# A YOCO-style decode step: the product of gate and up on GpSimd, the selector and the first join earlier

### Which function is being tuned?

```python
def swiglu(x, w_gate, w_up, w_down):
    return (jax.nn.silu(x @ w_gate) * (x @ w_up)) @ w_down

h = h + swiglu(rmsnorm(h, norm_ffn[l]), ffn_w_gate[l], ffn_w_up[l], ffn_w_down[l])
kv = (rmsnorm(h, kv_norm) @ kv_w)        # after layer 0
```

### What was edited?

Three orders change and one step moves to another engine. `multiply` goes, unchanged in its two instructions and its waits, from the vector engine to GpSimd, where a loop over the items issues it for every seven-product up item: for layer 0 behind the first `few_tokens`, for layer 1 at the end of GpSimd's program. `join_first` of the next item goes ahead of `sums(third)`. `selector(sel_b, 3)` goes from behind layer 0's last down chunk to ahead of it.

```diff
@@ the vector engine: multiply is taken out
-        def multiply(it):
-            for mt in range(2):
-                dve.wait_ge(g_act, it.up + 2 * (it.j // 2) + mt + 1)
-                dve.wait_ge(free[1], 2 * it.use + mt + 3)
-                dve.tensor_tensor(ug[:, mt, :], ug[:, mt, :], sg[:, mt, :], ALU.mult).then_inc(v_up, 1)
-
@@ ffn, vector engine
                 if it.m is not None:
                     join_last(it)
-                    if it.j % 2:
-                        multiply(it)
@@
                 if ahead.m is not None:
                     sums_low(ahead)
+                if items[e + 1].m is not None:
+                    join_first(items[e + 1])
                 if third.m is not None:
                     sums(third)
                 if items[e + 1].m is not None:
-                    join_first(items[e + 1])
                     join_second(items[e + 1])
                 if e < 4:
                     operands_made(l, e)
             at = at_ffn[l]["down", LAST]
             if l == 0:
+                selector(sel_b, 3)
                 last_segment(at, 2)
             else:
                 segment(at, 2, residual, tail=False)
 
         spread_squares(1)
         ffn(0)
-        selector(sel_b, 3)
@@ GpSimd
         few_tokens(few_v, 0)
+        def multiply(it):
+            for mt in range(2):
+                pool.wait_ge(g_act, it.up + 2 * (it.j // 2) + mt + 1)
+                pool.wait_ge(free[1], 2 * it.use + mt + 3)
+                pool.tensor_tensor(ug[:, mt, :], ug[:, mt, :], sg[:, mt, :], ALU.mult).then_inc(v_up, 1)
+
+        def ffn(l):
+            for it in ffn_items(l):
+                if it.m is not None and it.j % 2:
+                    multiply(it)
+
+        ffn(0)
         pool.wait_ge(xn_ready, 3 * KT)
@@ GpSimd, behind the attention
+        ffn(1)
```

### What does the profiler show before the change?

One profiled execution on the slowest core, in us unless ns is written; L12 is line 12 of the kernel. 1 busy time (PEld: TensorE's weight loads), 2 busy tenths in 40 slices (PEclk: granted clock), 3 DMA queues, 4 the chain that ended last, 5 costly groups with the idle time before them and its releaser, 6 DMA issues.

```text
span 1581.8 us, 31230 instructions
## 1 busy us (share of the span) xinstructions
PE 1528.0 (97%) x12766; PEld 1439.3 (91%) x12766; DVE 1076.5 (68%) x1701; ACT 645.7 (41%) x1143; POOL 95.0 (6%) x155
## 2 busy tenths in 40 slices
PE   7999999999999999998999899998899999999998
PEld 6999999999999999997999756766699999999998
DVE  5338753368777878755256788977667968777952
ACT  6335221233333334334343667666453324333321
POOL 0000000000000000000000124544000000000000
PEclk9999999999999999999999999999999999999999
DMA  5247322322232323231224513104542222323232
GB/s 168 80 161 257 102 87 75 102 80 81 67 120 69 106 94 108 74 104 64 81 86 155 170 37 125 54 2 135 134 107 81 89 78 88 120 68 120 68 104 73
DMA packets 135821, 157.14 MB, mean 99 GB/s; under 512 B 11803, under 2 KB 119635, under 8 KB 135283
## 3 DMA queue, kind: packets, MB, share of 16 engines
q1 hardware_dynamic: 135618, 155.42, 31.1%
q10 hardware_dynamic: 80, 0.02, 0.0%
HBM read 149.58 MB, written 14.16 MB: 104 GB/s over the span
## 4 chain that ended last, share of the span: by engine, by line
PE 76%; DVE 14%; ACT 6%; issue 2%; POOL 0%; DMA 0%; DVEq 0%; SPq 0%; ACTq 0%
PE PS L718 39%; PE PS L748 11%; PE PS L949 11%; PE PS L1223 2%; PE PS L1140 2%; PE PS L1238 2%; DVE wlA L2257 1%; DVE wlB L2261 1%; ACT whA L1633 1%; PE PS L755 1%; PE PS L1195 1%; DVE wl L1954 1%; PE PS L1103 1%; DVE sums L2242 1%; DVE sums L2245 1%
## 5 line engine op out<-in xcount | busy, mean ns | idle before, releaser
L1460 ACT ACTIVATE wh<-raw 128x2048 fp32r<-128x2048 f32 (+2 forms) x90 | 143.4, 1593 | 194.2 <-PE PS L718 143.8
L1954 DVE TENSOR_TENSOR wl<-raw,wh 128x2048 fp32r<-128x2048 f32 (+2 forms) x90 | 170.2, 1891 | 70.9 <-ACT wh L1460 70.8
L2008 DVE TENSOR_TENSOR hT<-PS,hT 128x544 f32<-128x544 f32 (+1 forms) x104 | 75.2, 723 | 136.4 <-PE PS L718 135.8
L949 PE MATMUL PS<-opH,whA 128*128 128x272 f32 x512 | 148.7, 291 | 5.8 <-DVE sg L2270 3.0
L949 PE MATMUL PS<-opL,whA 128*128 128x272 f32 x512 | 148.1, 289 | 0.0
L949 PE MATMUL PS<-opH,wlA 128*128 128x272 f32 x512 | 147.8, 289 | 0.0
L748 PE MATMUL PS<-wh,act0h 128*128 128x256 f32 x448 | 129.6, 289 | 7.4 <-DVE sel_b L2091 7.4
L718 PE MATMUL PS<-act0h,wh 128*128 128x272 f32 x640 | 133.5, 290 | 0.4 <-DVE sg L2153 0.4
L718 PE MATMUL PS<-act0l,wh 128*128 128x272 f32 x640 | 132.3, 288 | 0.0
L718 PE MATMUL PS<-act0h,wl 128*128 128x272 f32 x640 | 132.3, 288 | 0.0
L748 PE MATMUL PS<-wl,act0h 128*128 128x256 f32 x448 | 127.0, 284 | 0.0
(11 more groups left out here) (403 smaller groups left out, 3926.9 us busy)
## 6 DMA issues: line engine op xcount, KB each, us to landing
raw<-in_ffn_w_gate SPq DMA_DIRECT2D x44, 512.0 KB
raw<-in_ffn_w_up SPq DMA_DIRECT2D x44, 512.0 KB
raw<-in_a_w_in SPq DMA_DIRECT2D x32, 512.0 KB
raw<-in_ffn_w_down SPq DMA_DIRECT2D x64, 256.0 KB
raw<-in_a_w_out SPq DMA_DIRECT2D x16, 512.0 KB
crows<-in_cache_kv_cmp SPq DMA_DIRECT2D x32, 256.0 KB, 2.9
cache<-in_state_kv_win SPq DMA_DIRECT2D x8, 1024.0 KB, 6.8
out_kv_win_sample<-in_state_kv_win SPq DMA_DIRECT2D x8, 1016.0 KB
```

What stands on the lines that cost most here:

```text
L949: mm = pe.matmul(PS[:, bank, 0:HALF], w, X[:, x, k, :], start=(k == 0 and not last and X is opH), stop=(k == 3 and last))
L1460: act.activation(wh[:, rs, 0:kn, :], raw[:, rs, 0:kn, :], ACT.Copy).then_inc(w_hi, 1)
L1954: dve.tensor_tensor(wl[:, rs, 0:kn, :], raw[:, rs, 0:kn, :], wh[:, rs, 0:kn, :].bitcast(F32), ALU.subtract).then_inc(w_ready, 1)
L2008: dve.tensor_tensor(h, psum_u(s, mt), h, ALU.add).then_inc(free[s], 1)
```

### How fast was the old version?

| | |
|---|---|
| median of 3 runs | 1587.46 us |
| lowest, highest | 1587.44, 1588.08 us |
| the profiled execution | 1583.63 us |
| its span, first to last instruction | 1581.8 us |
| mean granted TensorE clock | 0.993 |

### What was predicted before the run?

TensorE, busy 97% of the span, was taken as the bound. The selector's -8.1 us and +14.0 for the multiplies, with the join's gain already in them, made +5.9: 1593.4 us, range 1584.0 to 1601.0 us.

### Did it help?

The kernel needs nearly the same time, 0.35% more.

The changed kernel takes 1592.1 us (median of 8 runs) against 1587.45 us (8 runs): ratio 1.0035, 95% interval 1.0021 to 1.005. It is slower by 3.3 to 7.9 us. Its profiled execution took 1590.76 us, with a span of 1589.0 us, 7.2 us above the span before.

The account below looks back on a forecast made before the run.

Parts of the forecast that it names:

- Part 1, the selector: Layer 0's K/V projection: the early selector removes the stall and 1.5 us of low clock, less 0.7: gain 8.1 us.
- Part 2, the join: Last up chunk: `join_first` ahead of `sums` removes two stalls a layer, but alone gives about 0.2 us a layer.
- the ceiling of 5 us: TensorE's stalls on `join_first`, 4.9 us over both layers, limit what the second and third parts can win: 0.3%.
- w: Up item: time from `join_last` to the end of the weights' split; 6.94 us before, forecast 8.84 with the change.
- Part 3, which path: Up item: `join_last`, two multiplies, ScalarE, `sums_low`, `w_ready`, TensorE; the 5.44 us behind `first_out` don't shrink.
- Part 3, which items: Only up items whose next but one is a seven-product item delay TensorE: four a layer, 7.0 us a layer.
- Part 3, the price D: Duration of one multiply on GpSimd at 544 elements: taken as 1.2 us, between 1.10 and 1.31.
- Part 3, the clock: A TensorE stall of 3.6 us might lower its clock: 3 us at most, kept in the range only.
- No hold-up: Rival: GpSimd and the vector engine don't delay each other; sum -1.2 us, 1586.3 us, no change; chance 0.16.
- The multiplies cost the path no more: Rival: no more than on the vector engine, split at the old 6.94 us; 1579.0 us; chance 0.09.
- As much again: Rival: a second full input doubles a GpSimd multiply to 2.2 us; +21.9 us, 1609.4 us; chance 0.07.
- The selector brings nothing: Rival: something else is late in the K/V projection's first item, 7 us of gain gone; +13, 1600.5 us; chance 0.08.

Follow-up runs that it names:

- e4: The changed kernel, with the vector engine waiting for both GpSimd multiplies before it begins `blocks_low`; 1583.59 us, ratio 0.9996 to the kernel before.
- e9: The changed kernel, with only those multiplies on GpSimd whose next but one is a down item; 1572.95 us, ratio 0.9922 to the kernel before.
- e5: The changed kernel with the multiplies back on the vector engine, selector and `join_first` still moved; 1571.56 us, ratio 0.9918 to the kernel before.
- e10: e4 with the second input of each GpSimd multiply made a broadcast, which alters the result; one run, 1580.25 us beside 1584.28 for the kernel before.
- e1: The kernel before with only the selector moved ahead of layer 0's last down chunk; 1577.48 us, ratio 0.9954.
- e6: The changed kernel with the weights' split put first in up items on the vector engine and ScalarE; 1573.17 us, ratio 0.9924 to the kernel before.
- e7: e5 with the order of e6, the multiplies on the vector engine; 1569.4 us, ratio 0.9898 to the kernel before.
- e3: The kernel before with only the multiplies moved to GpSimd; 1604.23 us, ratio 1.0131.

### Why the prediction came out as it did

The time, 1592.1 against 1593.4 us forecast, and the sign are right. The terms are not all right: what part 2 gains and what part 3 costs were both taken too small, and they have opposite signs.

- **Part 1, the selector: right.** Forecast -8.1 us, with a wait of 0.7 us on `part_bl`; measured -8.5 by the stages, with a wait of 0.5. The rest of the item runs at full clock, as this window of the changed kernel shows against the earlier trace rows:

```profile
727.20:733.00 5.80, 5.80 (x52) 5.80 (x50) 5.41 (x6) 4.75 (x6) 2.09 (x2) 1.00 0.02 4
```

- **Part 2, the join: mis-sized, about 0.2 us a layer forecast, 2.25 measured.** The step that failed is the ceiling of 5 us on what the removed stalls are worth, with the next limit right behind them. I read the matmuls' waits only the earlier trace rows, 4.9 us in four; the weight loads wait 8.0 us in ten. And I carried the old w of 6.94 over as a fixed number, though the same move makes the vector engine's chain shorter, by some 0.3 us for each item. The end of chunk 4 is paced by that chain, as I said, but the pace itself changed.
- **Part 3, which path: right.** Two multiplies, ScalarE, the split, TensorE. The 5.44 us behind `first_out` came out as 5.44. With D at its measured 1.35 us, 6.44 + 2D is 9.14; the trace has 9.13. Without hold-up 5.55 + 2D is 8.25; e4 has 8.29. `sums_low` began 6.16 us behind `join_last` where 5.9 was named, which is the same error in D.
- **Part 3, which items: right.** e9 shows that the pairs ahead of down items cost nothing. But each layer has five stalls, not four: the fifth item of chunk 4 waits 0.65 us as well.
- **Part 3, the price D: mis-sized.** I took 1.2 us and gave 1.10 to 1.31 as the ends; it is 1.35. The ends came from instructions with a broadcast input, and the rival that named this difference took it as a doubling (2.2 us) instead of as something in between. Eight pairs at 0.30 us more are 2.4 us. The Trainium skill (GPSIMD Engine Reference, Performance versus the Vector engine) has 4497 ns for 2048 elements; the estimate in proportion was 1.19 us at 544, and the runs show 1.35, so the measurement decides.
- **Part 3, the clock: left out of the sum, 4.5 us.** I held a stall of 3.6 us for a possible loss and put at most 3 us in the range. Windows of the changed kernel behind the stalls of 3.37 us (the columns as above):

```profile
654.80:656.00 1.20, 1.12 (x7) 1.12 (x7) 1.17 (x3) 0.00 (x0) 0.00 (x0) 0.74 0.05 14
656.00:658.00 2.00, 2.00 (x10) 2.00 (x10) 1.38 (x3) 0.46 (x1) 0.00 (x0) 0.50 0.77 255
658.00:660.00 2.00, 2.00 (x15) 2.00 (x14) 0.83 (x1) 1.97 (x4) 0.00 (x0) 0.80 0.02 7
1506.50:1512.00 5.50, 5.49 (x24) 5.49 (x25) 3.67 (x5) 2.43 (x4) 0.00 (x0) 0.50 0.29 95
1512.00:1513.00 1.00, 1.00 (x9) 1.00 (x9) 0.04 (x1) 0.00 (x0) 0.00 (x0) 0.93 0.00 0
```

Each window's length times what the clock lacks of 1 gives 0.3 + 1.0 + 0.4 = 1.7 us in layer 0 and 2.75 + 0.07 = 2.8 us in layer 1. That is why layer 1 pays 10.57 us for the same stalls for which layer 0 pays 9.58. Waits of the weight loads, 19.8 less e5's 3.9, and the clock's 4.5 make 20.4 us, where the stages show 20.15. The same sum for e4 is 9.5 + 3.4 = 12.9, where the stages show 12.73.

Together: the join came out 4.1 us better than forecast, the multiplies 5.75 worse (20.15 for 14.4), the selector 0.4 better, which makes +7.2 for +5.9 in the span (D and clock alone would give 6.9 for the 5.75; where the 1.1 us went, the traces don't tell); the ratio puts it at +3.3 to +7.9. That the total lies so close to the forecast is in good part luck: an error of 4.1 us in part 2 hid most of the 5.75 in part 3.

**The rivals.** "No hold-up" is refuted by e4: apart, the pair takes 2.67 us, together 3.51. "The multiplies cost the path no more" needed D below 0.83; it is 1.35. (0.83 is where my sum is zero; a gain of 3.2 us, what a measurement can tell, would have needed w below 7.7 and D below 0.63.) "As much again" is refuted by the 0.26 us between e10 and e4. "The selector brings nothing" by e1.

**What stays open.** Why the attention stage, which no edit touches, is 2.2 to 4.3 us longer than before in e1, e5, e6, e7, e9 and e10, and not in the changed kernel. In e1, e5 and e7 a stretch at the lower clock is longer; for the others the cause isn't known. No run was aimed at it.

### What carries over to other kernels?

An instruction moved to an idle engine is free only where nobody on the critical path waits for its result: ask who waits for it, and count its duration there, hold-up of the other engine included, before counting what its old engine wins. If the path can be cut by order, cut that first: putting the weights' split ahead of the product brought the cost of the multiplies on GpSimd from 20 to 3.4 us, and with that order too they were best left on the vector engine. Read the waits of TensorE's weight loads beside those of its matmuls; here they were the ones that summed to the time gained and lost.

### What did the runs show of the hardware?

- GpSimd takes 1.35 us for a multiply of 128x544 with two full inputs and 1.09 with a broadcast second one; the vector engine takes 0.72.
- The hold-up works both ways. In the changed kernel a vector subtraction that takes 1.22 us alone took 2.26 beside a pair of multiplies, and the pair 3.67 instead of 2.67. From the vector engine's timeline:

```profile
436.38 2.26 DVE L1954 TENSOR_TENSOR wl<-raw,wh 128x1024 fp32r<-128x1024 f32 x1 [0.33 <-ACT wh L1460]
```

From GpSimd's:

```profile
436.21 3.67 POOL L2701 TENSOR_TENSOR ug<-ug,sg 128x544 f32<-128x544 f32 x2 [412.43 <-DVE ug L2288]
```

- TensorE's clock went to 0.50 (1.2 GHz) with all four stalls of 3.37 and 2.51 us (the changed kernel, e4), with two of the seven of 1.83 and 1.84 us in e3, and with none of the six of 1.58 and 1.59 us in the changed kernel. A stall of 2.0 us did both in one execution. A window of e10 behind its stall of 2.00 us in layer 0:

```profile
651.00:653.00 2.00, 2.00 (x18) 2.00 (x17) 0.85 (x2) 1.02 (x2) 0.00 (x0) 1.00 0.67 222
```

A window of it behind the stall of 1.99 us in layer 1:

```profile
1499.00:1501.00 2.00, 2.00 (x11) 2.00 (x10) 0.62 (x1) 1.35 (x2) 0.00 (x0) 0.50 0.47 159
```
